# Reordering the first layer's tail and the two ends of the dense feed-forward layer in a 1-core fp32 transformer trunk

### What is the reference?

```python
# SEQ = 256 rows, D = 1024, fp32; one differential-attention layer + dense SwiGLU,
# one chunked-attention layer + top-2-of-8 expert SwiGLU, final RMSNorm
h = rmsnorm(x, attn_norm[0])
o = diff_attention(h, ...)                 # 8 heads of 128; lam from four short vectors
#   inside: p = softmax(q1 k1) - lam * softmax(q2 k2);  o = p @ v, per head
#           o = rmsnorm(o, subln_g, 1e-5) * (1 - lam_init)      per head
#           return o.reshape(B, S, D) @ w_o
x = x + o
h = rmsnorm(x, ffn_norm[0])
x = x + (silu(h @ w_gate) * (h @ w_up)) @ w_down     # FF_DENSE = 2816, in 11 chunks of 256
# then layer 1: chunk_attention and moe_swiglu, and the final rmsnorm
```

### What was edited?

- The heads' norms become four groups: 0 to 3, 4 to 5, 6, 7. TensorE issues head 7's output one `rows_part` earlier, transposes tile 6 and tile 7 apart, each between `rows_part` calls, and tile 7 gets a bank of its own (`tr_place`, `tr_tiles`). ScalarE makes `w_hi` of the last `w_o` unit after head 6's output and head 7's `pT`, VectorE moves that unit's `w_lo` by one step too.
- The steps of lambda (ScalarE's exponent and router copy, VectorE's `lambdas()`) come after the splits of units 5 and 6 and after `pair_sums(2, ...)`.
- VectorE adds the second half of `x` and makes `hT_lo` before it makes `w_lo` of the dense layer's second unit.
- Dense chunk 1 is accumulated in banks 7 and 5 (`dense_banks`); its first unit is multiplied ahead of chunk 0's transposes, its second behind them. Down of chunk 0 is split in halves, with a wait for chunk 1's product ahead of the second, which writes bank 5.
- Chunk 10's transposes stand between the two halves of chunk 9's down, and chunk 10 has its own `last_aT_hi` and `last_aT_lo`.
- The loop over chunk pairs runs one time less, and that pair is written out. The numbers of semaphore counts follow.

```diff
--- before.py
+++ after.py
@@ -74,7 +74,7 @@
 
 STAGES0 = (0, 2, 4, 1, 3, 5)
 STAGES1 = (0, 1, 2, 3, 4, 5)
-NORM_GROUPS = ((0, 4), (4, 6), (6, 8))
+NORM_GROUPS = ((0, 4), (4, 6), (6, 7), (7, 8))
 
 
 C_IDENT, C_FLIP, C_BEFORE, C_ONES, C_IOTA, C_TRI, C_BUCKET = 0, 128, 256, 384, 512, 640, 704
@@ -262,7 +262,18 @@
 
 
 
-        TR_BANKS = ((6, 7, 4, 5), (0, 1, 4, 5), (6, 7, 4, 5), (6, 7, 4, 5), (0, 1, 6, 7), (0, 1, 6, 7))
+        TR_BANKS = ((6, 7, 4, 5), (0, 1, 4, 5, 7), (6, 7, 4, 5), (6, 7, 4, 5), (0, 1, 6, 7), (0, 1, 6, 7))
+
+        def tr_place(n, k):
+
+            if n == 1 and k == KT - 1:
+                return TR_BANKS[n][4], 0
+            return TR_BANKS[n][k // 2], (k % 2) * SEQ
+
+        def tr_tiles(n, k):
+
+            return KT * n + (k + 1 if n == 1 and k >= KT - 2 else (k // 2 + 1) * 2)
+
         diag = ff[:, 0:SEQ].rearrange("p (t q) -> p t q", t=TT)
         lgT = rrow[0:N_EXPERTS, :]
         ffa = pT[:].rearrange("p a b c -> p (a b c)")[:, 0:512]
@@ -287,6 +298,10 @@
         def dense_gate_up_done(i, j, first):
 
             return At(U_DENSE + 1) if first and j == 0 else At(U_DENSE + 3 * j, None if first else i)
+
+        def dense_banks(c):
+
+            return (7, 5) if isinstance(c, int) and c == 1 else (0, 1)
 
         def dense_units(i, j, first):
 
...
@@ -531,9 +546,9 @@
             def hT_high(n, gain, tiles=range(KT)):
 
                 for k in tiles:
-                    if k % 2 == 0:
-                        act.wait_ge(tr_mm, 4 * n + k // 2 + 1)
-                    act.activation(hT_hi[:, k, :], ps[:, TR_BANKS[n][k // 2], (k % 2) * 256:(k % 2) * 256 + 256], ACT.Copy,
+                    bank, first = tr_place(n, k)
+                    act.wait_ge(tr_mm, tr_tiles(n, k))
+                    act.activation(hT_hi[:, k, :], ps[:, bank, first:first + SEQ], ACT.Copy,
                                    scale=gain(k)).then_inc(hT_hi_ok, 1)
 
             def qkv(at):
@@ -592,12 +607,12 @@
                 hi(at + 2)
                 hi(at + 3)
                 hi(at + 4)
+                hi(at + 5)
+                hi(at + 6)
                 act.wait_ge(lam_dot, 1)
                 act.activation(lam[:, 2:4], lam[:, 0:2], ACT.Exp).then_inc(lam_exp, 1)
                 act.wait_ge(ld_rout, 16)
                 act.activation(rout_hi[:], rout[:], ACT.Copy).then_inc(rout_hi_ok, 1)
-                hi(at + 5)
-                hi(at + 6)
 
                 hi(at + 7)
                 exponents(0, 0)
@@ -641,9 +656,9 @@
                 exponents(7, 7)
                 head_pT(6)
                 hT_high(1, gain, (4, 5))
-                hi(wo + 3)
                 head_out(6)
                 head_pT(7)
+                hi(wo + 3)
                 head_out(7)
                 hT_high(1, gain, (6, 7))
 
@@ -691,19 +706,19 @@
             act.wait_ge(ld_dgain, 16)
             hT_high(2, lambda k: dgain[:, k:k + 1])
             squares(1, 1)
-            act.wait_ge(root_ok, 5)
+            act.wait_ge(root_ok, 6)
 
             def dense_silu(c, gate_up):
                 act.wait_ge(units_used, gate_up.count())
                 act.wait_ge(da_ok, c)
                 for t in range(TT):
-                    last = act.activation(ff[:, t * DCH:(t + 1) * DCH], ps[:, t, 0:DCH], ACT.Silu,
+                    last = act.activation(ff[:, t * DCH:(t + 1) * DCH], ps[:, dense_banks(c)[t], 0:DCH], ACT.Silu,
                                           scale=rstd[:, t:t + 1])
                 last.then_inc(dsilu_ok, 1)
 
-            def dense_aT(c):
+            def dense_aT(c, dst=aT_hi):
                 act.wait_ge(dT_mm, c + 1)
-                act.activation(aT_hi[:], ps[:, 6, :], ACT.Copy).then_inc(dT_hi_ok, 1)
+                act.activation(dst[:], ps[:, 6, :], ACT.Copy).then_inc(dT_hi_ok, 1)
 
             def dense_pair(i, first=False):
                 for j in range(2):
@@ -720,12 +735,12 @@
             hi(At(U_DENSE + 3 * N_DCH - 1))
             dense_silu(N_DCH - 1, At(U_DENSE + 3 * N_DCH - 3))
             hi(At(U_QKV1))
-            dense_aT(N_DCH - 1)
+            dense_aT(N_DCH - 1, last_aT_hi)
             hi(At(U_QKV1 + 1))
             squares(2, 0)
             hT_high(3, lambda k: gcol[:, 8 + k:9 + k])
             squares(2, 1)
-            act.wait_ge(root_ok, 6)
+            act.wait_ge(root_ok, 7)
             qkv(At(U_QKV1))
             attention(At(U_WO1), lambda k: cst[:, C_ONES:C_ONES + 1])
             hi(At(U_WO1 + 1))
...
@@ -896,14 +911,14 @@
                         elif n in (2, 3, 5) and k % 4 == 0 and t == 0:
                             pe.wait_ge(x_ok, 2 * {2: 1, 3: 2, 5: 3}[n] - 1 + k // 4)
                         src = xn if n in (1, 4) else x
-                        at = (k % 2) * 256 + t * P
+                        bank, at = tr_place(n, k)
+                        at = at + t * P
                         if n == 2:
                             rows = src[:, t, k // 4 * 512:k // 4 * 512 + 512].rearrange("p (q k) -> p k q", k=4)[:, k % 4]
                         else:
                             rows = src[:, t, k * P:(k + 1) * P]
-                        last = pe.transpose(ps[:, TR_BANKS[n][k // 2], at:at + P], rows, ident)
-                    if k % 2 == 1:
-                        last.then_inc(tr_mm, 1)
+                        last = pe.transpose(ps[:, bank, at:at + P], rows, ident)
+                    last.then_inc(tr_mm, 1)
 
             def wait_hT(n, k):
 
@@ -1122,15 +1137,21 @@
                 for k in range(2):
                     wait_hT(1, 4 + k)
                     rows_part(wo + 2, 0, 1, k)
-                head_output(7)
+                    if k == 0:
+                        head_output(7)
                 for k in range(2):
                     rows_part(wo + 3, 2, 1, k)
-                pe.wait_ge(xn_ok, 3)
-                transpose_input(1, (6, 7))
+                    if k == 0:
+                        pe.wait_ge(xn_ok, 3)
+                        transpose_input(1, (6,))
+                wait_hT(1, 6)
+                rows_part(wo + 2, 0, 1, 2)
+                pe.wait_ge(xn_ok, 4)
+                transpose_input(1, (7,))
+                rows_part(wo + 3, 2, 1, 2)
+                wait_hT(1, 7)
                 for half in range(2):
-                    for k in range(2, 4):
-                        wait_hT(1, 4 + k)
-                        rows_part(wo + (2 + half), 2 * half, 1, k)
+                    rows_part(wo + (2 + half), 2 * half, 1, 3)
 
             def qkv(at):
                 for n in range(6):
@@ -1221,12 +1242,15 @@
             first_layer(At(U_QKV0), At(U_WO0))
             transpose_input(2)
 
-            def dense_gate_up(c, at, fresh=None):
-
-                if not isinstance(c, int) or c > 0:
-                    pe.wait_ge(da_ok, c)
+            def dense_half(c, at, kh, fresh=None):
+
+                gemm_rows(at + kh, 4 * kh, 4, lambda t: dense_banks(c)[t], tok, kh == 0, kh == 1, fresh)
+
+            def dense_gate_up(c, at):
+
+                pe.wait_ge(da_ok, c)
                 for kh in range(2):
-                    gemm_rows(at + kh, 4 * kh, 4, lambda t: t, tok, kh == 0, kh == 1, fresh)
+                    dense_half(c, at, kh)
 
             def dense_transpose(c):
                 pe.wait_ge(da_ok, c + 1)
@@ -1238,33 +1262,58 @@
                                             ffa[:, t * DCH + f * P:t * DCH + (f + 1) * P], ident)
                 last.then_inc(dT_mm, 1)
 
-            def dense_down(c, at, first=False, last=False):
+            def dense_down_half(half, at, high, low, first=False, last=False):
+
+                h, l = unit(at, 2)
+                for t in range(TT):
+                    for f in range(2):
+                        rows, cols = slice(f * SEQ + t * P, f * SEQ + (t + 1) * P), slice(half * 512, half * 512 + 512)
+                        mm = mm3(ps[:, 2 + 2 * half + t, :], high[:, rows], low[:, rows],
+                                 h[:, f, cols], l[:, f, cols], first and f == 0, last and f == 1)
+                if half == 1:
+                    mm.then_inc(units_used, 1)
+                return mm
+
+            def dense_down(c, at):
 
                 pe.wait_ge(dT_lo_ok, c + 1)
-                h, l = unit(at, 2)
                 for half in range(2):
-                    for t in range(TT):
-                        for f in range(2):
-                            rows, cols = slice(f * SEQ + t * P, f * SEQ + (t + 1) * P), slice(half * 512, half * 512 + 512)
-                            mm = mm3(ps[:, 2 + 2 * half + t, :], aT_hi[:, rows], aT_lo[:, rows],
-                                     h[:, f, cols], l[:, f, cols], first and f == 0, last and f == 1)
-                    if last and half == 0:
-                        mm.then_inc(down_half, 1)
-                mm.then_inc(units_used, 1)
-
-            def dense_pair(i, first=False):
+                    dense_down_half(half, at, aT_hi, aT_lo)
+
+            def dense_pair(i):
```

(77 more changed lines are left out.)

### Where does the old version spend its time?

One profiled execution on the slowest core, in us unless ns is written; L12 is line 12 of the kernel. 1 busy time (PEld: TensorE's weight loads), 2 busy tenths in 40 slices (PEclk: granted clock), 3 DMA queues, 4 the chain that ended last, 5 costly groups with the idle time before them and its releaser, 6 DMA issues.

```text
span 1423.3 us, 19063 instructions
## 1 busy us (share of the span) xinstructions
PE 1390.9 (98%) x6670; PEld 1153.2 (81%) x6670; DVE 1119.6 (79%) x940; ACT 940.0 (66%) x868; POOL 60.7 (4%) x76
## 2 busy tenths in 40 slices
PE   9998999999989999999999999999999999999996
PEld 7886888878876888888888888888888888888885
DVE  6775545457566888888888888888888888888897
ACT  4665443444375777777777777777777777777774
POOL 2001000000011200000000000000000000001100
PEclk9999999999999999999999999999999999999999
DMA  9945777654433899999999999999999999999992
GB/s 337 350 148 165 249 253 249 224 199 157 144 128 123 317 394 393 385 395 381 376 382 386 377 371 394 364 375 395 365 380 391 389 379 369 393 363 391 395 395 115
DMA packets 200718, 453.32 MB, mean 318 GB/s; under 512 B 7569, under 2 KB 30290, under 8 KB 200674
## 3 DMA queue, kind: packets, MB, share of 16 engines
q1 hardware_dynamic: 193280, 426.27, 81.8%
q0 software_dynamic: 7184, 26.38, 4.9%
q10 hardware_dynamic: 210, 0.08, 0.0%
HBM read 432.26 MB, written 20.45 MB: 318 GB/s over the span
## 4 chain that ended last, share of the span: by engine, by line
PE 76%; issue 16%; DVE 3%; ACT 2%; DMA 2%; POOL 1%; ACTq 0%; POOLq 0%; DVEq 0%
PE ps L880 23%; PE ps L882 22%; PE ps L881 22%; PE ps L979 2%; PE ps L1344 1%; DVE w_lo L1507 1%; PE ps L980 1%; DMA rout<-in_moe_router 1%; POOL qk L498 1%; ACT w_hi L516 1%; DMA y_rows<-v 0%; PE ps L904 0%; PE ps L944 0%; PE ps L1309 0%; PE ps L1237 0%
## 5 line engine op out<-in xcount | busy, mean ns | idle before, releaser
L1507 DVE TENSOR_TENSOR w_lo<-raw,w_hi 128x2048 fp32r<-128x2048 f32 x399 | 909.8, 2294 | 184.5 <-ACT w_hi L516 183.7
L516 ACT ACTIVATE w_hi<-raw 128x2048 fp32r<-128x2048 f32 x399 | 764.7, 1919 | 260.9 <-PE ps L882 220.9
L880 PE MATMUL ps<-w_hi,hT 128*128 128x512 f32 x1200 | 477.7, 398 | 2.6 <-DVE hT L1583 1.4
L882 PE MATMUL ps<-w_hi,hT 128*128 128x512 f32 x1200 | 469.1, 391 | 0.0
L881 PE MATMUL ps<-w_lo,hT 128*128 128x512 f32 x1200 | 468.4, 390 | 0.0
L880 PEld LDWEIGHTS ps<-w_hi,hT 128*128 128x128 f32 x1200 | 226.2, 188 | 50.0 <-DVE hT L1583 1.7
L882 PEld LDWEIGHTS ps<-w_hi,hT 128*128 128x128 f32 x1200 | 225.7, 188 | 48.6
L881 PEld LDWEIGHTS ps<-w_lo,hT 128*128 128x128 f32 x1200 | 226.3, 189 | 44.3
L880 PE MATMUL ps<-w_hi,aT_hi 128*128 128x512 f32 x528 | 205.8, 390 | 1.8 <-DVE aT_lo L1788 1.4
L882 PE MATMUL ps<-w_hi,aT_lo 128*128 128x512 f32 x528 | 205.5, 389 | 0.0
L881 PE MATMUL ps<-w_lo,aT_hi 128*128 128x512 f32 x528 | 205.4, 389 | 0.0
(11 more groups left out here) (222 smaller groups left out, 805.1 us busy)
## 6 DMA issues: line engine op xcount, KB each, us to landing
raw<-in_moe_w_gate_up SPq DMA_DIRECT2D x224, 1024.0 KB, 7.9
raw<-in_moe_w_down SPq DMA_DIRECT2D x112, 1024.0 KB, 7.3
raw<-in_dense_w_gate_up SPq DMA_DIRECT2D x22, 1024.0 KB, 5.8
raw<-in_chunk_w_qkv SPq DMA_DIRECT2D x12, 1024.0 KB, 5.0
raw<-in_diff_w_qkv SPq DMA_DIRECT2D x11, 1024.0 KB, 16.8
raw<-in_dense_w_down SPq DMA_DIRECT2D x11, 1024.0 KB, 4.8
y_rows<-qk POOLq DMA_DIRECT2D x9, 512.0 KB, 6.9
raw<-in_diff_w_o SPq DMA_DIRECT2D x4, 1024.0 KB, 9.3
```

The source lines that it names most:

```text
L516: act.activation(w_hi[:, at.split, :], raw[:, at.raw, :], ACT.Copy).then_inc(hi_ready, 1)
L880: pe.matmul(o, hi_a, hi_b, start=start, stop=False)
L882: return pe.matmul(o, lo_a, hi_b, start=False, stop=stop)
L1507: dve.tensor_tensor(w_lo[:, at.split, :], raw[:, at.raw, :], w_hi[:, at.split, :].bitcast(F32), ALU.subtract).then_inc(lo_ready, 1)
```

### How fast was the old version?

| | |
|---|---|
| time, median of 3 runs | 1425.92 us (1423.57 to 1426.63) |
| the profiled execution | 1425.18 us, span 1423.3 us, mean granted TensorE clock 0.996 |
| TensorE (PE) busy | 1390.9 us, 98% |
| VectorE (DVE) busy | 1119.6 us, 79% |
| ScalarE (ACT) busy | 940.0 us, 66% |
| GpSimd (POOL) busy | 60.7 us, 4% |
| HBM traffic | 452 MB, mean 318 GB/s over the span |

### What was expected?

TensorE was taken to bound the kernel, its filled idle time going straight to the end. Terms 1.2 + 1.4 + 1.5 + 1.8 + 1.4 + 1.1 = 8.4 us, less 0.6, left 7.8: 1418.1 us, between 1414.8 and 1421.8.

### Did it help?

The kernel now needs 0.58% less time.

The changed kernel takes 1416.68 us (median of 6 runs, 1415.43 to 1417.40); the kernel before, run beside it, takes 1425.11 us (6 runs). The ratio is 0.9942 with a 95% interval of 0.9928 to 0.9956, so about 8.3 us less. The profiled execution has a span of 1413.7 us, against 1423.3 before, and a mean granted TensorE clock of 0.997.

What follows compares the result with a forecast made beforehand.

Steps and rivals of the forecast that it cites:

- Lambda steps moved behind two splits: First layer: lambda steps hold ScalarE and make one split and one pair of sums late; 0.6 + 0.6 = 1.2 us go.
- Heads 6 and 7 normed and transposed apart: First layer's w_o: wait for hT and idle ahead of transposes, about 2 us gone, some 0.6 given back by later split.
- x's second addition ahead of a split: Ahead of the dense layer: 1.8 us wait for x, from an addition queued behind a 2.29 us split; 1.5 us gained.
- Dense chunk 1 begun ahead of chunk 0's transposes: Start of the dense layer: the second chunk begun early fills the 1.8 us wait for chunk 0's product.
- Last chunk's transposes inside the down ahead of it: End of the dense layer: chunk 10's transposes inside a down fill the 1.4 us wait for aT_lo.
- small new waits: Whole change: 0.6 us taken off the summed gain for small new waits in the tighter order.
- Clock around the start of the dense layer: After the idle stretches: TensorE granted 0.63 of its clock for 4 us, costing 1.5 us; 1.1 us expected back.
- The forecast's way to a slowdown: Middle of the dense chunks: lower clock for 20 us costs 10 us, giving about 1428; chance of slower 0.03.
- The rival that the gain is mainly clock that any shift would bring: Lambda-only follow-up's rival: gain mostly second-layer clock recovered, which any shift changes; about 3.2 us less; no chance given.

### Why was the prediction right, and which of its steps were not?

The forecast was 1418.1 us, within 1414.8 to 1421.8; the changed kernel took 1416.7. The main cause of the measured 8.3 us is the one it named: idle time of TensorE is filled in the first layer and at both ends of the dense layer. Between matching TensorE instructions of the two traces, that is 1.5 us at the lambda steps, 1.7 at the heads' norms, 2.1 behind dense chunk 0 and 1.1 at the end of the dense layer, less 0.7 at x's additions and 0.5 in the qkv matmuls behind the dense layer: 5.2 us. The second part is TensorE's clock, 3.2 us in that pair of profiles. Over all runs the mean granted clock rose from 0.9954 (25 runs) to 0.9970 (11 runs), and 0.0016 of 1420 us is an estimated 2.3 us. The remaining 1.2 us of the 9.6 between the two spans lies behind the heads' transposes of layer 1, where nothing was changed. Most of it, 0.8 us, stands at one place in the experts, where the kernel before waited 0.39 us for a split and the changed one did not. Some of it is chance of the execution: a second profile of the changed kernel ended 8.9 us ahead of the same profile of before.

Step by step:

- **Lambda steps moved behind two splits, forecast 1.2 us: right.** The lead is 1.54 us, since a third wait of 0.2 us for nmax behind the two went too. Alone the step made the kernel 1.7 us faster (0.3 to 3.1). Its mechanism was a little different from the forecast, which had ScalarE held until the router had landed: for the router it waited only 0.5 us, and ahead of that 10.4 us for VectorE's lambda products, and VectorE 3.0 us for the load of the lambda vectors.
- **Heads 6 and 7 normed and transposed apart, forecast 2 less 0.6: right.** 1.69 us, with a new wait of 0.4 us for w_lo of the last `w_o` unit.
- **x's second addition ahead of a split, forecast 1.5 us: this step missed.** From the slot of x's first transpose to the first dense matmul the trace took 4.40 us before and 4.63 after, and 0.45 us of the 4.40 was the reduced clock, so apart from the clock this stretch got 0.7 us longer. The forecast looked at the split ahead of the second addition and not at the one ahead of the first, the dense layer's first unit. In the new order VectorE begins that split at 119.37 us, since ScalarE makes its high part only behind tile 7, and the first addition has to wait for its end: TensorE idles 1.7 us there instead of 1.8 later. The reordering is still needed: with it put back, in an otherwise changed kernel, TensorE waits 1.69 and 2.10 us for x and the kernel keeps only 4.3 of its 8.3 us. So the step has no gain of its own in the comparison with before, because the earlier finish of `w_o` and the queue of splits use it up, and it is what lets the earlier steps' lead through.
- **Dense chunk 1 begun ahead of chunk 0's transposes, forecast 1.8: right.** The wait of 1.84 us for chunk 0's product (pT) is gone, with 0.25 us of slower starts behind it, and nothing came in its place.
- **Last chunk's transposes inside the down ahead of it, forecast 1.4 less some of the 0.6 for small new waits: right.** 1.7 us gained, 0.6 given back: in the new order x's last transposes wait less, but the first qkv matmul behind them now waits 0.4 us for hT, so that matmul comes 2.9 us behind the last slot of the down instead of 2.3.
- **Clock around the start of the dense layer, forecast 1.1: right in kind, somewhat small.** 1.6 us, 0.45 of it in x's transposes and 1.12 in the first dense chunk. With matmuls of constants, whose result is never read, put into the same idle stretches of the kernel before, the clock stood at 1.00 there and the kernel was 2.3 us faster (1.0 to 3.7), though no useful matmul was moved. So in the first layer the reduced clock follows the idle time, and it has a price of its own besides. The forecast's way to a slowdown, 20 us of reduced clock in the dense chunks, stands in no profile: none has more than 4 us of it in a row behind 100 us.
- **Clock of the second layer: not in the sum.** The kernel before had 0.61 for 4 us at 418 us, worth 1.6 us; both profiles of the changed kernel have 1.00 there. All five other kernels that were profiled still had a reduced clock there, the one with only x's order put back among them, though from the second layer's start on its work is the same. The idle time of TensorE ahead of that stretch does not tell them apart: pieces of 0.73 and 1.91 us stand there in all eight profiles. Why the changed kernel escapes is open.

The forecast gain of 7.8 us lies so near the measured 8.3 partly by luck, since errors cancelled: x's step brought 2.2 us less than forecast, and the second layer's clock, which was not in the sum, 1.6 us.

The rival that the gain is mainly clock that any shift would bring is out: the lambda steps alone gained 1.7 us, the first layer's steps 4.0, the dense steps 2.0, and each of these kernels had the second layer's stretch in its profile. The first layer's and the dense steps give 6.0 us together and the whole gives 8.3, but this difference of 2.3 us lies within the noise of the three measurements (about 3 us, an estimate from their intervals). What speaks for a real one is the clock: each part alone leaves idle time somewhere and has a lower mean clock, 0.9959 and 0.9947, than the whole, 0.9970.

The Trainium skill, "TensorE: Matmul & The Clock Gate", section "Part 1: The HAM clock gate", lists two states of the clock, 1.2 and 2.4 GHz, and says that how busy TensorE has recently been decides between them. The traces agree on these levels: with 512 columns, matmuls of the kernel before start 0.43 us apart in the reduced stretch and 0.23 us apart behind it, and a mean of 0.63 over 4 us is a stretch that lies partly at 1.2 and partly at 2.4 GHz.

```profile
129.62 0.63 PE L882 MATMUL ps<-w_hi,hT 128*128 128x512 f32 x1
130.05 0.63 PE L880 MATMUL ps<-w_hi,hT 128*128 128x512 f32 x1
131.41 0.39 PE L881 MATMUL ps<-w_lo,hT 128*128 128x512 f32 x1
131.64 0.40 PE L882 MATMUL ps<-w_hi,hT 128*128 128x512 f32 x1
```

They agree on idle time as the cause in the first layer: with it filled, 128 to 132 us stood at 1.00 instead of 0.63. They do not show it as certain in one execution: the changed kernel and the one with the dense layer's order put back have the same order and the same idle stretches on TensorE up to 125 us, and had 1.00 and 0.57 from 124 to 128 us.

### What carries over to other kernels?

When a queue is reordered to bring one instruction forward, list everything that stands ahead of its first use in the new order, the neighbour that was harmless before included: here one split left the queue ahead of x and another was already waiting there. Where a tensor engine at 98% busy idles in pieces of 1 to 2 us close together, price the clock behind them as well as the waits, from the stretches at a reduced clock that the trace shows; here it was a quarter to a third of the gain. And test the parts of such a change together as well as alone: here the two largest parts gave 2.3 us less than the whole, which is about as much as the noise allows.

### What did the runs show of the hardware that was not expected?

- Two profiles of the changed kernel showed no stretch at a reduced clock in the first layer, while the same TensorE work in front of a dense layer in its old order showed one (0.57 from 124 to 128 us). A single profile of a stretch like this cannot be taken for the rule; the mean clocks of many runs can.
- Every kernel with the new dense order has slightly slower qkv matmuls in layer 1, whose code is the same, at full clock. From the small matmuls for the inverse root (`ps<-ff,cst`) to the scores behind the wait for v it takes 57.66 us in the changed kernel, 57.65 in the one with the dense steps alone and 57.65 with x's order put back; 57.03 in the kernel before, with the lambda steps alone and with the first layer's steps alone. The means of one matmul (count, busy us, mean ns) from 325 to 380 us, before and then after:

```profile
L979 PE MATMUL ps<-hT,w_hi 128*128 128x512 f32 x117 | 40.9, 395 | 0.0
L980 PE MATMUL ps<-hT,w_lo 128*128 128x256 f32 x117 | 32.5, 278 | 0.0
```

```profile
L994 PE MATMUL ps<-hT,w_hi 128*128 128x512 f32 x96 | 34.0, 399 | 0.0
L995 PE MATMUL ps<-hT,w_lo 128*128 128x256 f32 x96 | 27.0, 281 | 0.0
```

  Ahead of the inverse root it is the other way, by 0.1 us: 11.24 us from the first qkv matmul in the changed kernel, 11.38 before. TensorE waits for nothing in either stretch. The cause is open; together it costs 0.5 us.
